# Head-pair stage of an RWKV-7 kernel: the variance sums in the upper halves of banks 6 and 7, the low-rank products behind the bonus sums

## What was changed

The variance sums of the pairs ahead of the last go to the upper halves (columns 256 to 511) of banks 6 and 7. The low-rank products of the next pair are issued right behind the bonus sums, and wait for `g_ready` of the pair before. The wait of TensorE for `var_read` now stands behind the products into bank 2, ahead of the product into the upper halves of banks 6 and 7. ScalarE waits for `bv_ready` ahead of the Ln of the variance; the Ln and the Exp stay ahead of the sigmoids. The table load for the sigmoids is written out ahead of them, and the one for Ln and Exp moves from behind x1 to right behind the sigmoids. On VectorE the copy of the next pair's vectors comes first and the mask `mrb` comes behind the decays.

```diff
@@ -1289,8 +1289,8 @@
                  self.u4_ready, self.lv_ready, self.v4_ready, self.mm_ready, self.dr_ready, self.x1_ready,
                  self.wz1_ready, self.y_ready) = signals(sem("rwkv_scalar_results"), 14)
                 (self.ysq_ready, self.yrstd) = signals(sem("rwkv_moments_scalar"), 2)
-                (self.wend_ready, self.bv_ready, self.masked_l, self.masked_lk, self.masked_ub,
-                 self.v1_ready, self.l2_plus, self.l4_plus, self.v2_ready, self.l8_plus, self.dt_ready, self.mt_ready,
+                (self.wend_ready, self.bv_ready, self.masked_l, self.masked_lk, self.v1_ready,
+                 self.masked_ub, self.l2_plus, self.l4_plus, self.v2_ready, self.l8_plus, self.dt_ready, self.mt_ready,
                  self.mm_plus, self.m2_plus, self.wz0_ready, self.gi_ready, self.rh_ready, self.pt_ready,
                  self.c1_ready) = signals(sem("rwkv_vector_results"), 19)
                 (self.yn1_ready, self.yn2_ready) = signals(sem("rwkv_normed_vector"), 2)
@@ -1633,7 +1633,7 @@
                     yield (bank[b][half(hd ^ late), lo_:lo_ + T // 2], half(hd),
                            slice(late * T // 2, (late + 1) * T // 2))
 
-        NORM_SUMS, BONUSES, VARIANCES, LAST_VARIANCES = ((0, 0), (3, 256)), ((6, 0), (7, 0)), ((0, 0), (1, 0)), ((2, 0), (3, 0))
+        NORM_SUMS, BONUSES, VARIANCES, LAST_VARIANCES = ((0, 0), (3, 256)), ((6, 0), (7, 0)), ((6, 256), (7, 256)), ((2, 0), (3, 0))
 
         def pe_prepare_norm(m, pe, q):
             pe_wait(pe, m.kk2_ready.sem, m.kk2_ready.by(q))
@@ -1805,16 +1805,18 @@
             if before:
                 pe_moment_var(m, pe, p, VARIANCES)
             head_sums(m.heads, m.rk, BONUSES).then_inc(m.bonus_ps.now(), 1)
+            if more:
+                if before:
+                    pe_wait(pe, m.g_ready.sem, m.g_ready.by(p))
+                pe_prepare_low_rank(m, pe, nq)
             wait(m.btt_ready, m.ktt_ready)
             product(m.bt, m.at, 4, 0, 1)
             product(m.at, m.bt, 4, 256, 1).then_inc(m.l_ps.now(), 1)
-            if before:
-                pe_wait(pe, m.var_read, q)
-            if more:
-                pe_prepare_low_rank(m, pe, nq)
             wait(m.vt_ready)
             product(m.kt, m.at, 2, 0, 0)
             product(m.kt, m.rt, 2, 256, 0).then_inc(m.lk_ps.now(), 1)
+            if before:
+                pe_wait(pe, m.var_read, q)
             wait(m.bv_ready)
             product(m.bt, m.rt, 6, 256, 0).then_inc(m.ub_ps.now(), 1)
             if more:
@@ -1832,7 +1834,7 @@
             wait(m.l2_ready, m.u2_ready)
             crossing(mat(m.l2), mat(m.u2), 4, 0, CH, 1)
             crossing(mat(m.u2), mat(m.l2), 4, 256, CH, 1).then_inc(m.l4_ps.now(), 1)
-            wait(m.l2_plus, m.v1_ready)
+            wait(m.l2_plus, m.v1_ready, m.bv_ready)
             crossing(mat(m.l2p), mat(m.v1), 6, 0, CH, 1).then_inc(m.v2_ps.now(), 1)
             wait(m.masked_lk)
             crossing(mat(m.lak), tok(m.vt), 2, 0, CH, 1).then_inc(m.lv_ps.now(), 1)
@@ -1983,9 +1985,12 @@
             take(m.abt_ps, by_head(m.btt), four(two_banks(3, 256, 256)), m.btt_ready)
             take(m.ktt_ps, flat(m.ktt), bank[5], m.ktt_ready)
             if before:
+                act.wait_ge(m.bv_ready.sem, m.bv_ready.by(q))
                 act_moment_rstd(m, act, p, VARIANCES)
             if more:
+                nc.scalar.preload_act_table_set("sigmoid_and_others")
                 act_prepare_sigmoids(m, act, nq)
+                nc.scalar.preload_act_table_set("natural_log_exp_and_others")
             take(m.l2_ps, m.l2, four(two_banks(4, 256, 256)), m.l2_ready)
             take(m.l2_ps, m.u2, four(two_banks(4, 0, 256)), m.u2_ready)
             if more:
@@ -2002,8 +2007,6 @@
             if more:
                 act_prepare_r(m, act, nq)
             take(m.x1_ps, flat(m.x1), psum[:, 4 * 512:6 * 512], m.x1_ready)
-            if more:
-                nc.scalar.preload_act_table_set("natural_log_exp_and_others")
             take(m.wz_ps, m.wz[:, 1].rearrange("p c t -> p (c t)"), bank[7], m.wz1_ready)
             if more:
                 act_prepare_decays(m, act, nq)
@@ -2048,6 +2051,9 @@
                 dve_wait(dve, p, m.y_ready)
             nc.vector.tensor_copy(m.wend, m.wc.rearrange("p (c t) -> p c t", t=CH)[:, :, CH - 1]
                                   ).then_inc(m.wend_ready.now(), 1)
+            if more:
+                w(m.rk_ready)
+                dve_prepare_vectors(m, dve, nq)
             w(m.vt_ps)
             values = bank[2].rearrange("p (u i) -> p u i", i=HD)
             nc.vector.tensor_reduce(m.vsum, values, AX.X, ALU.add).then_inc(m.vsum_ready.now(), 1)
@@ -2058,8 +2064,6 @@
             for bonus, p_, t in straightened(BONUSES):
                 last = TTn(m.bv[p_, t], bonus, m.v[p_, t], ALU.mult)
             last.then_inc(m.bv_ready.now(), 1)
-            if more:
-                dve_prepare_vectors(m, dve, nq)
 
             def mask(x):
                 return x.unsqueeze(1).unsqueeze(1).broadcast_to([P, 2, CP, CH])
@@ -2072,8 +2076,6 @@
             w(m.lk_ps)
             TTn(m.lak, four(two_banks(2, 0, 256)), mask(m.upper), ALU.mult)
             TTn(m.mrk, four(two_banks(2, 256, 256)), mask(m.upper_incl), ALU.mult).then_inc(m.masked_lk.now(), 1)
-            w(m.ub_ps)
-            TTn(m.mrb, four(two_banks(6, 256, 256)), mask(m.upper_incl), ALU.mult).then_inc(m.masked_ub.now(), 1)
             w(m.masked_l)
             diagonal = m.eye.unsqueeze(1).broadcast_to([P, CP, CH])
             TTn(m.v1[:, 0], m.ud[:, 0], diagonal, ALU.add)
@@ -2082,6 +2084,8 @@
             last.then_inc(m.v1_ready.now(), 1)
             if more:
                 dve_prepare_decays(m, dve, nq)
+            w(m.ub_ps)
+            TTn(m.mrb, four(two_banks(6, 256, 256)), mask(m.upper_incl), ALU.mult).then_inc(m.masked_ub.now(), 1)
             w(m.l2_ready)
             TTn(m.l2p, m.l2, mask(m.eye), ALU.add).then_inc(m.l2_plus.now(), 1)
             if before:
```

## What the kernel has to compute

```python
def rwkv7_time_mix(x, ...):
    r, k, v = ...                                          # projections of shifted x, 1024 x 1024 each
    w = -softplus(-(w0 + tanh(xw @ w1) @ w2)) - 0.5        # low rank 64
    a = sigmoid(a0 + (xa @ a1) @ a2)                       # low rank 64
    g = sigmoid(xg @ g1) @ g2
    kk = (k * k_k) / norm(k * k_k)                         # per head
    k = k * (1.0 + (a - 1.0) * k_a)
    decay = exp(-exp(w))
    y = rwkv7_recurrence(r, decay, k, v, -kk, kk * a)      # per head
    mean = jnp.mean(y, axis=-1, keepdims=True)
    var = jnp.mean(jnp.square(y - mean), axis=-1, keepdims=True)
    y = (y - mean) * lax.rsqrt(var + LNX_EPS) * ln_g + ln_b
    bonus = jnp.sum(r * k * r_k, axis=-1, keepdims=True) * v
    return ((y + bonus) * g) @ w_o
```

## The kernel as it stood

| What | Before |
|---|---|
| device time, median of 3 runs | 1230.71 us |
| time of the profiled execution | the page gives its span alone; the three runs took 1234.03, 1230.71 and 1230.52 us |
| span of the profiled execution | 1230.3 us |
| TensorE matmul busy | 1143.7 us (93%) |
| VectorE busy | 530.6 us (43%) |
| ScalarE busy | 424.6 us (35%) |
| chain that ended last | PE 71%, DMA 19%, ACT 4%, DVE 3%, issue 2% |
| mean granted TensorE clock | 0.994 of full speed |

### Its profile

The page is one execution under the profiler, slowest core; times in us unless marked ns, Lnnn a source line. Parts: engine busy times, 40 slices in busy tenths (PEclk is TensorE's granted clock), DMA queues, the critical chain, the costliest instruction groups (busy, mean ns, idle before and its releaser), DMA issues.

```text
span 1230.3 us, 29459 instructions
## 1 busy us (share of the span) xinstructions
PE 1143.7 (93%) x12520; PEld 627.4 (51%) x12520; DVE 530.6 (43%) x1004; ACT 424.6 (35%) x823; POOL 205.6 (17%) x234
## 2 busy tenths in 40 slices
PE   6998999999999989899997889999999999998885
PEld 5455555555555644555553445544554555554442
DVE  6756464665555510511111125799941511111125
ACT  5335444454454331321111114556443321111113
POOL 2000000000000000222221110688800122221110
PEclk9999999999999999999999999999999999999999
DMA  4017111011010358799999998216602899999996
GB/s 160 3 54 285 57 55 41 20 58 42 20 58 20 125 182 344 284 371 422 421 423 422 423 390 350 71 69 245 251 1 74 321 337 421 421 422 422 422 403 258
DMA packets 53778, 281.97 MB, mean 229 GB/s; under 512 B 14956, under 2 KB 17132, under 8 KB 36496
## 3 DMA queue, kind: packets, MB, share of 16 engines
q1 hardware_dynamic: 43952, 263.73, 53.4%
q0 software_dynamic: 9408, 16.32, 3.6%
q10 hardware_dynamic: 288, 0.03, 0.0%
HBM read 265.84 MB, written 30.41 MB: 241 GB/s over the span
## 4 chain that ended last, share of the span: by engine, by line
PE 71%; DMA 19%; ACT 4%; DVE 3%; issue 2%; SPq 1%; DVEq 0%; ACTq 0%
PE psum L1602 14%; PE psum L968 10%; PE psum L2132 9%; PE psum L2427 8%; DMA h<-in_moe_w_gate_up_dram 7%; DMA big<-in_moe_w_gate_up_dram 7%; PE psum L1783 6%; DMA h<-rows 5%; PE psum L981 4%; PE psum L1906 1%; PE psum L935 1%; PE psum L2437 1%; SPq L417 1%; PE psum L2403 1%; PE psum L1932 1%
## 5 line engine op out<-in xcount | busy, mean ns | idle before, releaser
L968 PE MATMUL psum<-big 128*64 128x256 f32 x1536 | 188.7, 389 | 27.7 <-DMA big<-in_moe_w_gate_up_dram 14.6
L1602 PE MATMUL psum<-big 128*128 128x512 f32 x384 | 191.1, 618 | 7.7 <-ACT big L1653 4.3
L968 PEld LDWEIGHTS psum<-big 128*64 128x64 f32 x1536 | 105.9, 138 | 92.5 <-issue 27.4
L1102 DVE SCALAR_TENSOR_TENSOR big<-psum,big 128x128 f32<-128x128 f32 x64 | 22.5, 351 | 299.1 <-ACT big L1052 299.1
L981 PE MATMUL psum<-big 128*64 128x512 f32 x512 | 120.9, 593 | 1.0 <-ACT big L1058 0.7
L2132 PE MATMUL psum<-big 128*128 128x512 f32 x256 | 115.0, 602 | 0.8 <-ACT big L2530 0.8
L888 POOL DMA_INDIRECT chosen<-big x60 | 59.8, 997 | 319.0 <-ACT big L1063 138.9
L1975 ACT COPY big<-psum 128x512 f32<-128x512 f32 (+1 forms) x112 | 68.6, 649 | 115.9 <-PE psum L1783 114.0
L2372 POOL TENSOR_TENSOR big<-big 128x512 f32<-128x512 f32 x76 | 96.7, 1272 | 36.0 <-ACT big L2512 25.5
L1602 PEld LDWEIGHTS psum<-big 128*128 128x128 f32 x384 | 64.8, 189 | 62.2 <-issue 56.2
L2427 PE MATMUL psum<-big,conv_w 128*128 128x512 f32 x224 | 96.5, 592 | 0.0
(11 more groups left out here) (289 smaller groups left out, 1399.4 us busy)
## 6 DMA issues: line engine op xcount, KB each, us to landing
big<-in_moe_w_gate_up_dram SPq DMA_DIRECT2D x40, 2048.0 KB, 34.9
big<-in_moe_w_down_dram SPq DMA_DIRECT2D x64, 1024.0 KB, 30.0
conv_w<-in_moe_w_gate_up_dram SPq DMA_DIRECT2D x8, 2048.0 KB
h<-in_moe_w_gate_up_dram SPq DMA_DIRECT2D x8, 2048.0 KB
big<-in_moe_w_gate_up_dram SPq DMA_DIRECT2D x16, 1024.0 KB, 25.7
big<-in_rwkv_w_rkv_dram SPq DMA_DIRECT2D x24, 512.0 KB, 4.3
chosen<-h SPq DMA_DIRECT2D x8, 1024.0 KB, 12.1
conv_w<-in_conv_w_pw_dram SPq DMA_DIRECT2D x8, 1024.0 KB, 4.8
```

Source lines behind the costliest of these rows:

```text
L968: last = nc.tensor.matmul(o[half * SLOTS:(half + 1) * SLOTS, 0:F_EXP].rearrange("p (u f) -> p u f", u=2), m.xT[e // 2 % 2][:, c, (e % 2) * ...
L1602: last = nc.tensor.matmul(bank[b], m.w[:, n, c, :], x[:, c, :], start=(c == 0), stop=(c == C - 1))
```

## On the chip

The edit cost 1.3% of the run time.

The changed kernel takes 1247.88 us (median of 4 runs, 1246.01 to 1249.79) against 1231.41 us before (median of 4 runs). The ratio is 1.0126, with a 95% interval of 1.0108 to 1.0145: slower by 16.5 us. The forecast was slower by 10 us, 1240.5 us, with a range that ended at 1245: the direction held, the size did not. The profiled execution took 1246.01 us (span 1244.3), the fastest of the four.

The account below looks back on a forecast made before the run. TensorE was taken to bound the head-pair stage. Six pairs at 1.6 us gave 9.7, the last pair plus 1.1, the first perhaps minus 0.6: about plus 10 us, so 1240.5 us, range 1233 to 1245.

Parts of the forecast that it names:

- the pair stage is bound by TensorE: Head-pair stage: TensorE's matmuls run nearly without gaps, except waits for ScalarE of 4.6 us in 5 and 4.3 in 7.
- the chain bonus products, Ln, Exp, table load, sigmoid: Start of a pair: Ln comes 2.43 us later, 0.81 idle goes, so sigmoid and projection of k come 1.6 us later.
- TensorE's gaps grow from 1.53 to about 3.1 us: Ahead of k's projection in a pair: gaps of 0.92 and 0.61 us become one or two of 3.1 us together.
- the last pair's wait for `var_read` grows from 0.9 to about 2.0 us: Last pair, which has no sigmoids: TensorE's wait for the variance read grows, adding 1.1 us.
- The first pair, forecast 0.6 shorter: First pair, which has no variance: it may lose its wait of 0.6 us.
- nothing behind takes the delay up: Behind the projection of k: TensorE shows no other weighty wait for ScalarE in the stage; the delay passes to the end.
- the pair costs 1.6 us more and nothing else: Six pairs with a pair before and one behind: each 1.6 us longer, 9.7 us in sum, TensorE's work unchanged.
- The strongest way to the other side: Weight stream or a later TensorE gap takes up the delay while old `var_read` waits go: about 1227 us.
- the old wait for `var_read`: TensorE's wait ahead of the low-rank products: 0.9 us in each of seven pairs, which might really go.

## Looking back

### Why the prediction was right in its direction and wrong in its size

The main cause of the measured outcome is one wait. The variance sums now share banks 6 and 7 with the bonus sums, so ScalarE waits with its read of them until VectorE has read the bonus sums. The Ln of the variance starts 5.3 us into a pair instead of 2.85, and Ln, Exp, a table load of 1.28 us and the sigmoid follow in a row before TensorE may project k. TensorE stands still for 3.05 us of a pair instead of 1.53, and an undisturbed pair takes 50.94 us instead of 49.12. That wait alone, put into the kernel before, made it 1.0177 times as long (+21 us). With the Ln and Exp and their wait moved behind the sigmoids, the product that waits for them moved behind the first half of the projection, and everything else of the change kept, the kernel was faster than before (1224.97 against 1232.94 us). Putting the low-rank products back where they had been changed nothing (1.0155, against 1.0161 for the change in another session).

That a wait is needed there at all is what the Trainium skill says in "PSUM — Partial Sum Buffer", section "PSUM bank collisions raise a hardware error": two engines may not use one bank in the same partitions at the same time, reads of different columns included. No run here shows it, as none was made without the wait.

Point by point:

- That the pair stage is bound by TensorE, and that the projection of k waits for the chain bonus products, Ln, Exp, table load, sigmoid: right. The Ln was forecast 2.43 us later and the projection 1.6; measured were 2.46 and 1.66. An undisturbed middle pair grew by 1.82 us.
- That TensorE's gaps grow from 1.53 to about 3.1 us: right, 3.05.
- That the last pair's wait for `var_read` grows from 0.9 to about 2.0 us: it grew to 2.40, and from that pair's start to the end of the span it took 1.5 us more, where 1.1 was forecast. The first pair, forecast 0.6 shorter, was 0.9 shorter.
- That nothing behind takes the delay up: right in sum; the last pair began 12.5 us later and the span ended 14.0 us later.
- That the pair costs 1.6 us more and nothing else: this step failed. The sum held only waits and put the time of the matmuls behind them at no change, without giving a reason. Their number did stay the same (12520), their time did not: in or right behind the longer gaps the granted clock fell to its lower level (1.2 GHz) for a few us. In one pair it was 0.57 over 6.74 us, and the eight matmuls of the first half of the projection took 6.54 us instead of 3.67. In the profiled run of the change, two of the third to seventh pair lost 4.5 us together by it; in a second profile of the same kernel, three lost 8.0 us (262.7 us for the five pairs, less 245.6 before and the 9.1 of the later projection). The waits themselves were sized about right, 11.3 us in the profiled run against 10: 9.1 for these five pairs, 1.6 for the second (which holds a half-speed stretch too, and shorter stalls), 1.5 for the last, 0.9 less for the first. With the clock that reaches 16 to 19 us; the medians rose by 16.5 and 19.3. The span of the profiled run rose by 14.0 only, as its first pair also began 1.7 us earlier.

How far is the clock's part shown? Counting the third to seventh pair of each profile, 13 of 20 pairs had a half-speed stretch in the four in which TensorE stood for 2.7 us or more ahead of the projection (the change twice, the change with the low-rank products put back, the wait alone), and none of 15 in those with a stand of at most 1.53 us (before, the Ln and Exp behind the sigmoids, and the change with its gaps filled by wide products). Outside the count stands the change with its gaps filled by small products, which brought stalls of their own: of three pairs that stood for 2.1 to 3.0 us two had one, of two with 0.9 us none. In the nine such pairs of the change and of the change with the low-rank products put back, the clock fell 8.8 to 10.0 us into the pair, that is during the second wait (8.2 to 10.0). The filling with wide products is the test: the projection starts just as late, TensorE only works more, and the five pairs took 255.8 us instead of 266.1; the mean clock was 0.985 to 0.989 in its five runs against 0.980 to 0.985 in the four without it. "TensorE: Matmul & The Clock Gate" of the Trainium skill, section "Part 1: The HAM clock gate", says that a monitor gates the clock to half by how busy TensorE has lately been; the traces agree, with a stretch at the lower level in 13 of 20 pairs with the long stand and in none of 15 without it. What stays open is why 7 of the 20 had none, and how much of the 16.5 us the clock is in the median: filling the gaps moved the ratio from 1.0155 to 1.0152 only, well inside the intervals. In the profiles a stall of 4.48 us in the second pair, and in the last pair a half-speed stretch and two stalls of 1.69 and 1.36 us, gave back 5 us of the 10.

The forecast priced the strongest way to the other side at 1227 us, by losing the old wait for `var_read`, 0.9 us in each of seven pairs. That is 6.3 us off 1230.7, or 1224.4, so the price was not what its terms give; and the trace of before has this wait in six pairs, not seven. The wait did leave the low-rank products, and it bought nothing, since the sigmoids behind them had become later for another reason: with the low-rank products put back an undisturbed pair took the same 50.94 us.

### What to carry to other kernels

A new home for data in a bank that another engine still reads moves the first reader behind that engine: follow what else stands in the reader's queue behind it, and count from there. An operation that is freed early gains nothing while its reader is late, so move the reader (here the Ln and Exp) first and the sum second. When a forecast lengthens TensorE's gaps from 1.5 to 3 us in each pair, give the matmuls behind them a second price, at the lower clock, in more than half of the pairs (13 of 20 here), and widen the range on that side.

### What the runs showed of the hardware that was not expected

Two waits of 1.24 and 1.81 us, with 0.69 us of work between them, were followed by stretches at half speed in some pairs and not in others of the same run, so the same kernel's pairs took 50.9 to 54.5 us.

From the first of a row of 320 matmuls of 64x64 to the matmul behind them it was 8.56 us, with stalls of 1.25 and 1.78 us that end on nothing the profile shows, while 128 took 2.10 us. Such stalls are not a matter of long rows alone: one of 1.69 us stood in a row of 128. All 31 of over 0.38 us between 45 and 470 us of the eight profiles ended 1.26 to 1.57 us behind the end of a 16 KB packet of the instruction queue (q8), so they look like waits for instructions; no run tested this alone.
